# Values of the sample on three column tiles, and a first projection job that waits chunk by chunk

## The diff under test

The job `v2` is written as 8 chunks of three matmuls of 128 columns, each on its own 32 columns of the array and its own 32 rows of the bank, and ScalarE copies it out in three pieces. In the modulation, the sample is done first, the loops over tiles and chunks are exchanged, and the semaphores count chunks; the first job waits before each chunk in place of once for all.

```diff
# ScalarE: modulation, chunks 4 to 7
-            for t in range(2):
-                eng.wait_ge(xT_done, t + 1)
-                for k in range(4, 8):
+            eng.wait_ge(xT_done, 2)
+            for k in range(4, 8):
+                for t in range(2):
                     ins = a.activation(hT[:, k, T0[t]:T0[t] + TS[t]], xT_at(t, k), ACT.Identity,
                                        bias=modc[:, 0, GROUP[t], k:k + 1], scale=modc[:, 1, GROUP[t], k:k + 1])
                 ins.then_inc(h1_act, 1)
...
# ScalarE: copy out of the bank
-                    ins = a.activation(vtok[0:TS[t], t, :], ps[0:TS[t], 0:384], ACT.Copy)
+                    if t < 2:
+                        ins = a.activation(vtok[:, t, :], ps[:, 0:384], ACT.Copy)
+                    else:
+                        for q in range(3):
+                            ins = a.activation(vtok[0:32, 2, P * q:P * (q + 1)], ps[32 * q:32 * q + 32, 0:P], ACT.Copy)
...
# VectorE: modulation, chunks 0 to 3, and the sample
-            for t in range(2):
-                dve.wait_ge(xT_done, t + 1)
-                for k in range(4):
-                    ins = v.tensor_scalar(hT[:, k, T0[t]:T0[t] + TS[t]], xT_at(t, k), modc[:, 1, GROUP[t], k:k + 1],
-                                          modc[:, 0, GROUP[t], k:k + 1], ALU.mult, ALU.add)
-                ins.then_inc(h1_dve, 1)
             dve.wait_ge(xT_done, 3)
             hs = hT[:, :, SEQ:NTOK]
             link(v.tensor_tensor(hs, bank[5][:, 0:256].rearrange("p (k t) -> p k t", k=DK),
                                  modc[:, 1, 1, :].unsqueeze(2).to_broadcast([P, DK, DEC]), ALU.mult))
             v.tensor_tensor(hs, hs, modc[:, 0, 1, :].unsqueeze(2).to_broadcast([P, DK, DEC]), ALU.add).then_inc(h1_dve, 1)
+            for k in range(4):
+                for t in range(2):
+                    ins = v.tensor_scalar(hT[:, k, T0[t]:T0[t] + TS[t]], xT_at(t, k), modc[:, 1, GROUP[t], k:k + 1],
+                                          modc[:, 0, GROUP[t], k:k + 1], ALU.mult, ALU.add)
+                ins.then_inc(h1_dve, 1)
...
# TensorE: the projection jobs
-            pe.wait_ge(h1_dve, 3)
-            pe.wait_ge(h1_act, 2)
...
                     t = int(name[1])
-                    for at, a, b in ((0, W_VA, W_QB), (256, W_VB, W_G)):
+                    if t < 2:
+                        for at, a, b in ((0, W_VA, W_QB), (256, W_VB, W_G)):
+                            for k in range(DK):
+                                ins = mm(ps[:, at:at + b - a], hT[:, k, T0[t]:T0[t] + P], win[:, k, a:b],
+                                         start=(k == 0), stop=(k == DK - 1))
+                    else:
                         for k in range(DK):
-                            ins = mm(ps[0:TS[t], at:at + b - a], hT[:, k, T0[t]:T0[t] + TS[t]], win[:, k, a:b],
-                                     start=(k == 0), stop=(k == DK - 1))
+                            for q, a in enumerate((W_VA, W_VA + P, W_VB)):
+                                ins = mm(ps[32 * q:32 * q + 32, 0:P], hT[:, k, SEQ:NTOK], win[:, k, a:a + P],
+                                         start=(k == 0), stop=(k == DK - 1))
                 else:
                     for k in range(DK):
+                        if n == 0:
+                            pe.wait_ge(*((h1_dve, k + 2) if k < 4 else (h1_act, k - 3)))
```

## The computation

```python
mod = jax.nn.silu(c) @ w_ada + b_ada
sh1, sc1, g1, sh2, sc2, g2 = jnp.split(mod[:, None, :], 6, axis=-1)
mix, state = mixer(x * (1.0 + sc1) + sh1)          # h, for prompt and sample
...
qa, ka, va, qb, kb, vb, g = jnp.split(h @ w_in, list(SPLIT_POINTS), axis=-1)
... # attention A and B, convolution, output projection
x = layer_norm(DEEPNORM_ALPHA * x + g1 * mix, ln_g[0], ln_b[0])
ffn = moe_ffn(x * (1.0 + sc2) + sh2, ...)          # top 4 of 32 experts
```

## Baseline

| what | value |
|---|---|
| time, median of 3 runs | 1290.24 us (1288.34 to 1290.7) |
| the profiled execution's own time | 1290.84 us |
| its span in the profile | 1289.1 us |
| mean granted TensorE clock | 0.917 of full speed |
| PE busy | 1026.4 us, 80% of the span |
| DVE, ACT, POOL busy | 317.9, 183.3, 55.0 us |
| DMA | 455.05 MB, mean 353 GB/s |

### Profiler output for the unedited kernel

One profiled execution on the slowest core, in us unless ns is written; L12 is line 12 of the kernel. 1 busy time (PEld: TensorE's weight loads), 2 busy tenths in 40 slices (PEclk: granted clock), 3 DMA queues, 4 the chain that ended last, 5 costly groups with the idle time before them and its releaser, 6 DMA issues.

```text
span 1289.1 us, 30824 instructions
## 1 busy us (share of the span) xinstructions
PE 1026.4 (80%) x12341; PEld 487.2 (38%) x12342; DVE 317.9 (25%) x1042; ACT 183.3 (14%) x512; POOL 55.0 (4%) x137
## 2 busy tenths in 40 slices
PE   3799897498997877868698969997896897867872
PEld 2455653343443332423343433442343343332331
DVE  0295456712211211211121211121111111111215
ACT  0101332411111100101011101110111111110101
POOL 2900000000004000000000000000000000000000
PEclk9799899599998977988899989999898999888987
DMA  9987773279999999999799899089979979999993
GB/s 325 335 293 267 222 274 157 102 294 421 420 420 420 420 420 421 420 420 396 329 421 419 338 419 418 8 339 420 413 319 419 421 326 420 421 419 421 422 420 138
DMA packets 78075, 455.05 MB, mean 353 GB/s; under 512 B 9067, under 2 KB 16661, under 8 KB 28769
## 3 DMA queue, kind: packets, MB, share of 16 engines
q1 hardware_dynamic: 73840, 449.26, 86.0%
q10 hardware_dynamic: 4145, 4.41, 1.1%
HBM read 451.59 MB, written 2.61 MB: 352 GB/s over the span
## 4 chain that ended last, share of the span: by engine, by line
PE 38%; DMA 24%; SPq 22%; DVE 8%; issue 5%; ACT 2%; ACTq 0%; DVEq 0%
DMA w<-in_w_e_out 22%; PE bank L1677 15%; SPq L407 10%; PE bank L1705 8%; SPq L410 6%; PE bank L1658 3%; SPq L388 2%; PE comb L1637 2%; PE bank L1548 1%; DMA w<-in_ln_b 1%; SPq L374 1%; DMA w<-in_w_ada 1%; PE bank L1693 1%; PE bank L1670 1%; SPq L483 1%
## 5 line engine op out<-in xcount | busy, mean ns | idle before, releaser
L1677 PE MATMUL bank<-w,mt 128*32 128x512 f32 x3264 | 389.6, 622 | 45.8 <-DMA w<-in_w_e_in 45.8
L1705 PE MATMUL bank<-w,mt 128*32 128x256 f32 x3264 | 197.2, 387 | 45.8 <-DMA w<-in_w_e_out 31.8
L1677 PEld LDWEIGHTS bank<-w,mt 128*32 128x32 f32 x3264 | 96.4, 113 | 301.2 <-issue 215.8
L1224 DVE TENSOR_SCALAR mt<-bank 128x256 f32<-128x256 f32 x51 | 21.6, 424 | 718.6 <-PE bank L1677 718.6
L1705 PEld LDWEIGHTS bank<-w,mt 128*32 128x32 f32 x3264 | 98.7, 111 | 127.6 <-DMA w<-in_w_e_out 48.1
L1658 PE MATMUL bank<-pick,hb 128*128 128x32 bf16 x2448 | 80.2, 179 | 67.3 <-issue 64.2
L1658 PEld LDWEIGHTS bank<-pick,hb 128*128 128x128 bf16 x2448 | 75.4, 97 | 91.8 <-issue 91.8
L823 ACT ACTIVATE mt<-mt 128x256 f32<-128x256 f32 x51 | 21.3, 417 | 493.5 <-DVE mt L1224 493.5
L1637 PE MATMUL comb<-mt,gpickT 32*128 32x256 f32 x832 | 80.9, 462 | 0.5 <-ACT mt L830 0.5
L1659 PE MATMUL bank<-pick,hb 96*128 96x32 bf16 x408 | 72.5, 179 | 0.0
L1637 PEld LDWEIGHTS comb<-mt,gpickT 32*128 32x128 f32 x832 | 35.4, 199 | 49.2 <-issue 46.5
(11 more groups left out here) (335 smaller groups left out, 816.2 us busy)
## 6 DMA issues: line engine op xcount, KB each, us to landing
w<-in_w_e_in SPq DMA_DIRECT2D x256, 1024.0 KB, 26.0
w<-in_w_e_out SPq DMA_DIRECT2D x128, 1024.0 KB, 21.3
w<-in_w_ada SPq DMA_DIRECT2D x12, 2048.0 KB, 11.0
w<-in_w_in SPq DMA_DIRECT2D x3, 2048.0 KB, 21.9
w<-in_w_in SPq DMA_DIRECT2D x2, 1024.0 KB, 21.5
w<-in_w_out SPq DMA_DIRECT2D x4, 512.0 KB, 10.1
w<-in_w_out SPq DMA_DIRECT2D x2, 1024.0 KB, 12.3
w<-mod_rows SPq DMA_DIRECT2D x4, 512.0 KB, 6.6
```

Source lines behind the costliest of these rows:

```text
L1677: ins = mm(quarter(bank[0][SLOTS * q:SLOTS * (q + 1), :], 0), xT[:, SLOTS * k:SLOTS * (k + 1)], quarter(slot[s], q), start=False, stop=(k ...
L1705: ins = mm(bank[0][SLOTS * q:SLOTS * (q + 1), 0:256], hid, slot[s][:, D * (k % 2) + 256 * q:D * (k % 2) + 256 * (q + 1)], start=False, sto ...
```

## A guess before measuring

The prediction put v2 on the path, with compute setting the pace behind it. First job 0, v2's shortening 3.0 us, copies nearly nothing: 1290.24 - 3.0 = 1287.2 us, range 1284.6 to 1290.2.

## Measured

The edit hardly moved the run time (-0.24%).

| what | before | after |
|---|---|---|
| time, median (14 runs each) | 1289.84 us (1287.05 to 1291.98) | 1285.95 us (1284.52 to 1289.52) |
| ratio to before, 95% interval | | 0.9976 (0.9967 to 0.9985) |
| the profiled execution's own time and span | 1290.84, 1289.1 us | 1286.8, 1285.1 us |
| mean granted TensorE clock | 0.917 | 0.908 |

The ratio is a gain of 3.1 us (1.9 to 4.3); the difference of the medians is 3.9 us. The kernel became faster, by about the 3.0 us forecast; the interval would hold 2 us as well.

The account below looks back on a forecast made before the run.

Parts of the forecast that it names:

- The first job is worth nothing: Projection stage, first job: any gain ends in TensorE's 2.98 us idle wait for w_ada; its term is 0.
- Three column tiles take 1.9 to 2.4 us: Last projection job, v2: streaming 128 columns per chunk instead of 384, estimated at 1.9 to 2.4 us instead of 5.36.
- Only 3.0 us of v2's saving (3.4 us as measured) arrive: Stores of mod_rows behind v2: they also wait for VectorE's row, so they start 3.0 us earlier, not 3.3.
- The three copies in place of one cost nearly nothing: Copy-out of v2: three small copies run while the stores of mod_rows are issued, so they cost nearly nothing.
- From the stores on, the 3.0 us are handed on unchanged: Behind the stores of mod_rows: everything hangs on compute, so the 3.0 us reach the end.
- The expert stage moves as a whole: Expert stage: the first loads that stall it wait for TensorE to free slots (25.88 us), so it all shifts.
- The way to the other side: Expert stage: shifted start meets other clock or load stalls, gain gone, 1292.8 us; slower by over 0.2% had chance 0.07.

Follow-up runs that it names:

- the kernel with neither job changed: The kernel before, with the second expert's range of blocks read from memory once more at its start; 1288.74 us, ratio 0.9997 (0.9986 to 1.0008).

## Afterwards

### Why the prediction was right, and where one step was off

The main cause of the outcome: the values of the sample (the last projection job, v2) stand on the path, and on three column tiles they take 1.92 us in place of 5.36; about 3 us of this saving reach the end. With that part alone the kernel had a ratio of 0.9976 (0.9964 to 0.9988) to the kernel before, the same as the full change (0.9976, 0.9967 to 0.9985). The forecast was 1287.2 us from a base of 1290.24, a gain of 3.0 us; the ratio gives 3.1 us (1.9 to 4.3).

- **The first job is worth nothing: right.** The forecast let its earlier start end in the wait for w_ada. With this part alone the ratio was 0.9995 (0.9986 to 1.0004), and TensorE went on at 75.12 us, as in the kernel with neither job changed (75.13). In the full change's profile the job started 1.80 us earlier (unchanged, it started anywhere from 44.84 to 46.27 us in six kernels) and TensorE then waited 5.14 us instead of 2.98 for w_ada.
- **Three column tiles take 1.9 to 2.4 us: right, at the fast end.** The estimate came from an adaLN job with the same streaming, 1.93 us; v2 took 1.92, with 48 records instead of 32. So 2.79 times faster for three tiles. The Trainium skill (TensorE: Matmul & The Clock Gate, section "Measured speedup vs the span model") states 2.38 times for three column tiles of 32 at 512 columns; the measurement here, at 128 columns, is better than that figure, and decides.
- **Only 3.0 us of v2's saving (3.4 us as measured) arrive, since the stores behind also wait for a row of VectorE: right, and shown.** The stores of mod_rows started 5.40 us after v2's start before and 2.46 after, 2.94 us less. With seven eighths of v2 taken out as well, the job lasted 0.40 us and the stores still started 2.46 us after its start; the ratio was 0.9980 (0.9968 to 0.9993). What holds the row was read wrong: the forecast let it hang on the adaLN job before v2, but that job ended at 136.66 us and the row began at 138.42. In VectorE's program three products of the convolution and two copies of keys stand ahead of the row, and the products waited for ScalarE (from the kernel before):

```profile
137.09 1.08 DVE L993 TENSOR_TENSOR hb<-hb 128x256 f32<-128x256 f32 x3 [6.81 <-ACT hb L680]
```

By this timeline it is the work ahead of the row that caps the gain at 2.9 us. Whether the row put first would give more was not tried.

- **The three copies in place of one cost nearly nothing: right.** Two of them run for 0.55 us from 139.44 and the third as the issue of the stores begins; the output stores began 1.39 us after the first store of mod_rows, and 1.22 us before the change. The Trainium skill (TensorEngine Tiling (Array Packing), section "PSUM Bottleneck") warns that after a fourfold speedup of TensorE the copy out of PSUM may become the bottleneck; here, at 2.79 times, it did not: the copies are done 0.89 us after v2, and the row of VectorE ends the wait.
- **From the stores on, the 3.0 us are handed on unchanged: this step missed.** The eight output stores behind took 4.56 us to issue instead of 3.85, so the table of the first exponential came 2.07 us earlier after v2's start, not 2.94 (2.34 us with the last job alone). Then the clock gave some back and took some. TensorE starts attention after a gap (4.37 us with the last job alone, 3.27 us with neither job changed) at half clock (1.2 of 2.4 GHz; granted 0.50 from 148 to 152 us with the last job alone, and from 152 to 156 us with neither job changed). With the last job alone it left half clock earlier: from the first transpose to the values of the third step took 155.60 - 148.07 = 7.53 us, and 158.85 - 150.71 = 8.14 us in the kernel with neither job changed. That is 0.61 us, and the expert stage starts 2.95 us earlier. But its first up-projection fell more into half clock and took 8.72 us in place of 7.45, so the first down-projection came only 1.68 us earlier. The full change moved the start of the stage by 2.34 us and the first down-projection by 2.55. The end cannot tell 2.3 from 3.0 us (1.9 to 4.3), so that the number came out this close is in part luck.
- **The expert stage moves as a whole: right.** With v2 run twice its start moved 5.13 us later, counted from v2's start, the stage kept its length (1027.1 us, and 1027.6 in the kernel with neither job changed) and the time rose by 4.0 us (2.2 to 5.8). As a whole does not mean to the tenth: with the last job alone the head start on the kernel with neither job changed was 1.68 us at the first down-projection and 3.17 us at the stall near 886 us.
- **The way to the other side, another pattern of clock or stalls in the expert stage:** it exists, but does not follow the change. From its first up-projection on, the expert stage took 1030.1 us in the profile of the kernel before and 1027.5 in that of the kernel after; it took 1027.6 in a profile of a kernel with neither job changed, and 1027.1, 1029.2 and 1029.7 in three with the short v2. Between the stalls at 886 and 1082 us the kernel before took 2.55 us longer than the kernel after, nearly all of the difference; the 16 matmul records behind the first of them took 1.93 us in place of 1.07. This is why the two spans lie 4.0 us apart where the early stages explain 1.4 to 1.6.

The two kernels started v2 at 136.48 and 137.46 us. The 0.98 us is no cost of the change that any run confirms: 0.46 is a later landing of w_ada and 0.46 a job at partly half clock behind that wait. With the first job alone changed v2 started at 136.18 us, in the kernel with neither changed at 136.33. In two kernels with the first job as before, v2 started 3.3 and 3.7 us later than in the kernel with neither changed; 2.0 us of this is the job v1, which ran for 7.4 us at partly half clock instead of 5.4, and 0.8 us the job behind the wait for w_ada (5.0 us instead of 4.15).

What stays open: why the stores issue more slowly. In the four kernels where they took 3.85 to 3.92 us they began 3.0 us or more after the last loads of w_out had been issued; in the four with 4.45 to 5.02 us they began within 0.14 us of them. Holding back SyncE's expert loads did not help (4.82 us). That the w_out loads are the cause fits all eight, but these four are also the four with v2 on three column tiles, and moving the loads was not tried.

### What to carry to other kernels

Ask of a shortened job what else its successor waits for: here the row of another engine capped 3.4 us of saving at 2.9, and cutting the job down to an eighth gave no more. A job followed by a wait for a load is worth nothing until the load comes earlier, however neatly its own start is moved up. And a single pair of profiles can differ by 2 to 3 us in a stage that nobody touched; run each part alone, and count times from the changed job's own start, before the difference of two spans is put down to a change.

### What the runs showed of the hardware

- Three f32 matmuls of 128 columns, each on 32 columns of the array, ran side by side: 24 of them in 1.92 us, which is 0.24 us for three. In the kernel before, 3072 columns took 5.36 us, which is 0.22 us for 128 columns.
- Issuing the same eight stores took ScalarE from 3.85 us to 5.02 us, always more when the issue followed closely on SyncE's w_out loads. SyncE's four expert loads took 1.77 to 1.84 us to issue with no output stores beside them or with these starting over 1 us later (the four stores of mod_rows beside them did not matter), and 2.66 to 3.33 us side by side with the output stores. The Trainium skill (DMA: Bandwidth & Descriptors, section "Issuing engines are not separate DMA queues") says that starting DMAs on several engines saves only the time of issue; here SyncE's own issue became longer beside the output stores.
- The half-clock spell falls on different jobs from kernel to kernel. The job v1, which was changed in none of them, took 5.40 us at full clock (granted 1.00) and 7.44 or 7.45 us where the spell fell on it (granted 0.50 from 129 to 133 us).
